# First tile's rows scaled and projected before the other tiles' in a hybrid attention/GLA/PEER step

### Which function is being tuned?

```python
h = rms_norm(x, g_norm_mix)                 # x * rsqrt(mean(x*x) + 1e-6) * g, rows of 1024
z = h @ w_in                                # 1024 x 4368; split into qa, ka, va, qb, kb, vb, gb, lr, gates
ya = sliding_window_attention(rope(qa), rope(ka), va, sinks)
yb = gated_linear_attention(qb, kb, vb, log_sigmoid(lr @ w_gate_up + b_gate) / 16, gb)
x = x + (sigmoid(ga) * (ya @ w_a) + sigmoid(gr) * (yb @ w_b)) @ w_out
h = rms_norm(x, g_norm_ffn)                 # PEER: 8 heads, top 16 of 128 x 128 experts each
x = x + sum_k softmax(score_k) * gelu(u[e_k] . h) * v[e_k]
y = rms_norm(x, g_norm_final)
```

### What does the change do?

VectorE scales tile A's rows before it copies the turned norm vectors, and multiplies A's turned halves by the gain before it scales B's rows. TensorE turns A, projects A's keys and values, and only then turns B and C and projects them. The identity matrix is loaded on the SP queue behind A's rows instead of on GpSimd's queue, and the loads of B's and C's rows are issued behind the key/value weights. The bank order follows.

```diff
     jobs = [("gvecT", "v")]
-    jobs += [(f"hT{t}.{half}", "v") for t in (A, B) for half in range(2)] + [("kv0", "a")]
-    jobs += [("hT2.0", "v"), ("hT2.1", "v"), ("kv1", "a"), ("kv2", "a")]
+    jobs += [("hT0.0", "v"), ("hT0.1", "v"), ("kv0", "a")]
+    jobs += [(f"hT{t}.{half}", "v") for t in (B, C) for half in range(2)] + [("kv1", "a"), ("kv2", "a")]
...
         def _(sp):
             sp.dma_start(x[:, A, :], x_prompt[0, 0:128, :]).then_inc(x_in[A], 16)
-            sp.dma_start(x[:, B, :], x_prompt[0, 128:256, :]).then_inc(x_in[B], 16)
-            sp.dma_start(xc[0:SAMP, :], x_sample.rearrange("b t d -> (b t) d")).then_inc(x_in[C], 16)
-            sp.dma_start(xc[SAMP:SAMP + META, :], meta_tokens).then_inc(x_in[C], 16)
+            sp.dma_start(cst[:, 0:P], cst_in[:, 0:P]).then_inc(ident_landed, 16)
             for unit, i, last in UNITS:
...
                 for dst, src in unit_dmas(unit):
                     sp.dma_start(dst, src).then_inc(unit_landed[i], 16)
+                if unit == "kv":
+                    sp.dma_start(x[:, B, :], x_prompt[0, 128:256, :]).then_inc(x_in[B], 16)
+                    sp.dma_start(xc[0:SAMP, :], x_sample.rearrange("b t d -> (b t) d")).then_inc(x_in[C], 16)
+                    sp.dma_start(xc[SAMP:SAMP + META, :], meta_tokens).then_inc(x_in[C], 16)
...
         def _(pool):
-            pool.dma_start(cst[:, 0:P], cst_in[:, 0:P]).then_inc(ident_landed, 16)
-
             unit_ready(pool, "q")
...
             turn_normed(A)
-            turn_normed(B)
             for t in TILES:
                 unit_ready(pe, "kv")
                 need(pe, f"hT{t}.1")
                 rows_of("kv", f"kv{t}", t, 0, 256 + RANK)
                 if t == A:
+                    turn_normed(B)
                     turn_normed(C)
...
             dve.memset(eps, EPS).then_inc(eps_ready, 1)
 
-            bank = drains("gvecT")
-            release(dve.tensor_copy(gT[:, :], bank[:, 0:19]), "gvecT")
-            need(dve, "gvecT")
-
...
             norm(A)
+            bank = drains("gvecT")
+            release(dve.tensor_copy(gT[:, :], bank[:, 0:19]), "gvecT")
+            need(dve, "gvecT")
+            keep_normed(A)
             norm(B)
-            keep_normed(A)
             norm(C)
             keep_normed(B)
             keep_normed(C)
```

### Where does the old version spend its time?

How to read it: one execution, slowest core, us unless ns; L and a number is a source line. 1 busy time by engine, 2 the same in 40 slices (tenths; PEclk the granted TensorE clock), 3 DMA queues, 4 the chain that set the end, 5 groups by cost and what they waited for, 6 DMA issues and landing times.

```text
span 964.0 us, 13022 instructions
## 1 busy us (share of the span) xinstructions
PE 732.3 (76%) x4618; PEld 379.3 (39%) x4618; DVE 591.5 (61%) x1472; ACT 383.5 (40%) x1175; POOL 297.2 (31%) x317
## 2 busy tenths in 40 slices
PE   6999989999999777766756666765766766766664
PEld 4777777576676323212312312311411411211121
DVE  2121463473656988766787667777766766754454
ACT  2141433332244544436574334335334334333344
POOL 3100010203232533433343343333333433333330
PEclk9999999999999877955775855756855855555555
DMA  9832228727999999999999999999999999999994
GB/s 332 292 128 88 88 88 256 274 66 279 421 425 422 426 426 426 426 426 427 426 426 428 425 427 427 426 427 423 427 426 426 426 426 427 427 425 428 425 426 173
DMA packets 67671, 347.39 MB, mean 360 GB/s; under 512 B 8932, under 2 KB 14151, under 8 KB 30727
## 3 DMA queue, kind: packets, MB, share of 16 engines
q0 software_dynamic: 42352, 306.16, 75.7%
q1 hardware_dynamic: 25120, 40.34, 12.3%
q10 hardware_dynamic: 134, 0.08, 0.0%
HBM read 344.03 MB, written 3.54 MB: 361 GB/s over the span
## 4 chain that ended last, share of the span: by engine, by line
DMA 43%; PE 34%; DVE 11%; ACT 6%; issue 5%; POOL 0%; ACTq 0%; DVEq 0%; POOLq 0%
DMA uv<-in_peer_uv,idx 42%; PE ps L708 10%; PE ps L1134 5%; DVE uv L2041 4%; PE ps L818 3%; PE ps L1147 3%; PE ps L1058 2%; PE ps L1112 2%; PE ps L700 1%; PE ps L799 1%; ACT wz L1456 1%; ACT acts L1453 1%; ACT L1445 1%; ACT acts L1445 1%; DMA gvec<-in_g_gla_norm 1%
## 5 line engine op out<-in xcount | busy, mean ns | idle before, releaser
L2041 DVE CUSTOM_DVE_ANT_0 uv<-ps,uv 128x1024 f32<-128x1024 f32 x288 | 350.7, 1222 | 188.5 <-DMA uv<-in_peer_uv,idx 160.8
L669 POOL DMA_INDIRECT uv<-in_peer_uv,idx x288 | 274.6, 953 | 460.0 <-PE ps L1134 397.1
L1134 PE MATMUL ps<-uv,wz 128*32 128x256 f32 x2304 | 265.6, 548 | 197.4 <-ACT wz L1456 196.8
L1445 ACT ACTIVATE acts<-dots 128x1 f32<-128x1 f32 x288 | 58.1, 202 | 364.7 <-DVE dots L2041 364.4
L1134 PEld LDWEIGHTS ps<-uv,wz 128*32 128x32 f32 x2304 | 54.0, 129 | 375.1 <-ACT wz L1456 352.1
L708 PE MATMUL ps<-hT,ring 128*128 128x256 f32 (+2 forms) x512 | 123.0, 399 | 0.0
L708 PEld LDWEIGHTS ps<-hT,ring 128*128 128x128 f32 x512 | 96.2, 190 | 22.4 <-issue 1.0
L1456 ACT ACTIVATE wz<-cst,acts 128x32 f32<-128x32 f32 x288 | 92.6, 322 | 9.4
L1453 ACT ACTIVATE acts<-acts,wT 128x1 f32<-128x1 f32 x288 | 84.8, 295 | 9.4
L1112 PE MATMUL ps<-hla,e 128*128 128x512 f32 x160 | 76.5, 568 | 9.6 <-DVE dots L2041 8.5
L1112 PE MATMUL ps<-hlb,e 128*128 128x512 f32 x128 | 72.3, 663 | 0.0
(11 more groups left out here) (338 smaller groups left out, 715.6 us busy)
## 6 DMA issues: line engine op xcount, KB each, us to landing
ring<-in_w_in SPq DMA_DIRECT2D x8, 2048.0 KB, 8.5
uv<-in_peer_uv,idx POOLq DMA_INDIRECT x288, 20.2
tslot<-in_w_out SPq DMA_DIRECT2D x2, 2048.0 KB, 20.0
ring<-in_w_peer_q SPq DMA_DIRECT2D x2, 2048.0 KB, 18.1
tslot<-in_w_branch_a SPq DMA_DIRECT2D x2, 1024.0 KB, 10.2
tslot<-in_w_branch_b SPq DMA_DIRECT2D x1, 2048.0 KB, 16.9
ring<-in_w_out SPq DMA_DIRECT2D x1, 2048.0 KB, 8.8
tslot<-in_w_peer_q SPq DMA_DIRECT2D x1, 2048.0 KB, 8.3
```

The source lines that it names most:

```text
L669: pool.indirect_dma_start(uv[s][:, :], None, peer_uv, bass.IndirectOffsetOnAxis(ap=idx[:, u, at:at + 1], axis=0)).then_inc(uv_landed[s], 16)
L1134: ins = pe.matmul(ps[32 * c:32 * c + 32, bank, c0:c0 + 256], wz[q % NS], uv[s][:, D + 256 * c:D + 256 * c + 256], start=opens, stop=True, ...
L1445: act.activation(acts[:, 0, s:s + 1], dots[:, s:s + 1], ACT.Gelu).then_inc(gelu_done, 1)
L2041: dve.tensor_tensor_reduce(u, rows, u, 1.0, 0.0, ALU.mult, ALU.add, dots[:, s:s + 1]).then_inc(dotted, 1)
```

### How long did it take before?

| | before |
|---|---|
| time, median of 3 | 964.89 us (964.72 to 964.95) |
| profiled execution, its own time | 966.01 us |
| its span | 964.0 us |
| TensorE busy | 732.3 us (76%) |
| VectorE busy | 591.5 us (61%) |
| ScalarE busy | 383.5 us (40%) |
| chain that ended last | DMA 43%, TensorE 34%, VectorE 11%, ScalarE 6%, issue 5% |
| DMA, 11.2 to 17.1 us | 406 to 414 GB/s |
| DMA, 60 to 100 us | 117 GB/s |
| DMA, 235 to 260 us | 422 GB/s |

### What was predicted before the run?

The prediction took the first 26 us to be bound by a chain of waits through TensorE alone. Terms of -1.25 us (earlier turn) and +0.85 us (idle gap) summed to -0.4 us, giving 964.5 us, range 963.5 to 965.7.

### Did it help?

New time over old: 1.0016, so close to no change.

| | before | changed |
|---|---|---|
| time, median (range), 22 executions each | 965.54 us (964.72 to 967.51) | 967.02 us (965.21 to 969.82) |
| ratio to before, 95% interval | 1 | 1.0016 (1.0009 to 1.0023) |
| span of the profiled execution | 964.0 us | 966.1 us |
| first turn of A starts | 9.45 us | 7.06 us |
| three key/value projections end | 25.45 us | 25.69 us |

The change makes the kernel slower by 0.16%, clear of the measurement's uncertainty. The 22 executions of before include the three of the table further up; their median is 965.54 us, 0.65 us above that of the three.

The account below looks back on a forecast made before the run.

Parts of the forecast that it names:

- within 0.2%: Whole kernel: no measurable change, chance 0.93; faster by over 0.2% had 0.04, slower by over 0.2% had 0.03.
- Scaling A's rows first gains 1.25 us: First 26 us: with A's rows ready by about 7 us, its turn starts near 8.2 instead of 9.45 us.
- The norm vectors' landing is a gate that the change leaves alone: Start of the kernel: the norm vectors' DMA stays the gate, and the new DMA order was expected to leave it.
- A's gain multiply, no longer covered by B's turn, leaves TensorE idle for 0.85 us: Between A's turn, ending at 10.05 us, and its projection, starting near 10.9: 0.85 us idle added.
- The sum: First 26 us: -1.25 us for the earlier turn plus 0.85 us for the idle gap, -0.4 us.
- the strongest way to slower: Gap between turn and projection puts off full rate, some seven more projection matmuls run slow: adds about 1.2 us, to 965.7.
- the unbroken rate: TensorE's first projections: full rate comes as long after the first turn as before, gaining another estimated 0.1 us.
- Nothing after 26 us changes: After the first 26 us: whatever these give is carried to the end, and nothing multiplies it.
- The new order of the loads brings no loss: B's rows land behind the weights near 10 us, long before their turn at 15; nothing later waits on the order.
- The 15.9 us of work from the first turn on: TensorE's turns and projections from 9.45 to 25.4 us: work unchanged at 15.9 us.

### Why was the prediction wrong?

The prediction gave 964.5 us, 963.5 to 965.7, and no measurable change. Measured were 967.02 us against 965.54, slower by 0.16% with an interval of 0.09 to 0.23%. The size stayed inside the forecast "within 0.2%"; the time lay outside the range, and the small gain of 0.4 us was a loss of 1.5. Of the distance in the absolute time, 0.65 us come from the starting point: the forecast was built on three executions of the kernel before at 964.89 us, and over 22 its median is 965.54.

- **Scaling A's rows first gains 1.25 us: right.** VectorE's order changed alone, with all else as before, had A's turn begin 0.27 us after that of the norm vectors instead of 1.52, and its projections ended 1.18 us earlier than those of a kernel of the old order whose norm vectors had landed at the same time. It took 964.78 us against 965.78 (ratio 0.9992); the interval, 0.9982 to 1.0001, just includes no change.
- **The norm vectors' landing is a gate that the change leaves alone: not settled, and it misled.** It differed from profile to profile, from below 6.4 to 7.8 us. The profile of the kernel before happened to be the latest, 1.1 us behind the changed one's, so the two profiles laid side by side show a loss of only 0.24 us in the front, where like landings show 1.16 us. In two of the changed kernels' profiles the vectors came so early that A's scaled rows were the last to arrive, by 0.3 us.
- **A's gain multiply, no longer covered by B's turn, leaves TensorE idle for 0.85 us: right in size (0.86 us), wrong in price.** This is the step that failed. The sum took the gap as 0.85 us and put what it does to TensorE's rate at nothing: the full rate was to come as long after the first turn as before. The main cause of the outcome is that it did not: with the idle gap behind A's turn the full rate came later, so that A's projection ran 6.29 us instead of 4.04. Without a gap the matmuls fell from 661 ns to 393 some 4.3 to 5.8 us after the first turn (four kernels, one profile each); with a gap of 0.86 to 1.45 us it took 6.2 to 9.0 us (four kernels). Counted from the start of A's projection, behind the gap, it was 3.3 to 5.3 us, as if the gap had made the wait for the full rate begin again. Filling the gap in the changed kernel with nine useless transposes let the slow matmuls end at about 12.8 us, where two profiles of the same front with the gap have 14.5 and 13.1; A's projection took 4.71 us and ended 0.55 us earlier, though it started 1.03 us later. The nearest two of these readings (5.8 and 6.2, 12.8 and 13.1) are no further apart than the reading allows (about 0.3 us either way), so the direction rests on the eight profiles together, and the size differs from execution to execution. The prediction had named this as the strongest way to slower and priced it at 1.2 us; the front gives 1.5 us (+1.1 against the -0.4 of the sum). The fault was to give the unbroken rate the likelier place.
- **Nothing after 26 us changes: wrong.** The 193 us behind the projections did stay the same to 0.1 us. But TensorE waits 1.4 us for the first list of experts at about 217 us, and in the profiled execution of the changed kernel the granted clock fell from 1.00 to 0.50 just after that wait and stayed there for 3.4 us, so that 32 matmuls took 8.55 us instead of 7.00 and the third gather and all behind it, which wait for them, started later. Three matmuls put into the wait kept the clock at 1.00 and the 32 at 7.02 us, and the time was 966.55 us, ratio 1.0005 (0.9996 to 1.0014), with none of 11 executions above 967.6, where the unfilled kernel had 8 of 22 above 968.1. The intervals of the two overlap. In the kernel before, the same fill changed nothing measurable (ratio 0.9995, 0.9986 to 1.0004).
- **The new order of the loads brings no loss: right.** With the loads put back and the rest of the change kept, the kernel took 968.84 us against 965.47, ratio 1.0020 (1.0008 to 1.0032), so the loss is not theirs. B's rows were not late in the changed kernel: they were scaled by 13.3 us and turned at 16.1. What was missed is that the weights, which landed at about 10.7 us in two profiles, are a second gate for a projection that could start at 9.8.

The sum that the runs give for the front, against the old order with the norm vectors landed alike: -1.3 us for scaling first, +0.86 us for the gap, and +1.4 us for some nine further matmuls at the slow rate (A's projection takes 6.29 us against 4.25, less the 0.6 us that the turns of B and C gain at the full rate) make, with 0.1 us of small differences, about +1.1 us. The list wait adds about 1.7 us in a part of the executions. In the times, with that wait filled in both kernels, the changed one took 966.55 us and the one before 965.67: 0.9 of the 1.5 us are then the front's, but the ranges overlap and the shares are not fixed more closely. The 15.9 us of work from the first turn on are 16.0 by the trace (9.45 to 25.45 us), which changes nothing.

The granted clock reads 1.00 in the first 26 us of every profile, though the matmuls show the half rate by their 661 ns; at the list wait it reads 0.50 where they are slow. The durations and the spacing (0.46 us apart, later 0.24) decide in the first case. The Trainium skill ("TensorE: Matmul & The Clock Gate", section "What's actually happening") says that the throttled state is the default and that activity releases it; the matmuls of all eight profiles agree, slow first and fast later. The same page, section "HAM oscillation — how this bites in real kernels", describes waits between groups of matmuls after which TensorE is throttled again. The clock of 0.50 behind the wait for the list agrees in kind only: the waits described there last about 3 to 5 us, this one 1.4. Nor is its length alone the reason, as in the same execution two longer waits, of 1.75 us before 113 us and 1.88 us before 138 us, left the clock at 1.00.

Open: why the wait for the list costs the clock in some executions and not in others. It did so in three of the four changed kernels' profiles that left the wait as it was, and in neither profile with the old turn order and no fill; with one profile each this is no proof that the change makes it more frequent. The three are also those whose projections ended last (25.69, 26.91 and 26.97 us; the others by 25.45 us at the latest), so it may hang on when the wait comes; no run varied that alone. The times don't separate it: above 968 us lay 8 of 22 executions of the changed kernel and none of the 22 of the kernel before beside it, but they hold the front's loss as well, and beside the later kernels 3 of 33 and 3 of 23 executions of the kernel before lay above 968 us too.

### What carries over to other kernels?

Work that was moved ahead on TensorE at the start of this kernel would have paid only if it had stayed joined to what follows: a gap of 0.9 us between the first turn and the first projection made that projection 2 us longer, of which the later turns gave back 0.6. Look for what covered a dependent step on another engine before taking it away (here B's turn covered A's gain multiply), and take the half of a reordering that fills idle time without opening new: in the medians VectorE's order alone gave -1.0 us (with an interval that just includes zero), the whole +1.5 us. When two profiles differ in when a DMA landed, set the stages against that landing before adding up a loss.

### What did the runs show of the hardware that was not expected?

A wait of 1.4 us followed by about 1 us of eight small matmuls was enough for TensorE to lose the full rate for some 3.4 us (granted clock 0.50, matmuls of 634 ns instead of 379), in three of the six profiles that left this wait unfilled; the other waits in the 193 us ahead of it left the clock at 1.00, two of 1.75 and 1.88 us among them. And the landing of the norm vectors, four DMAs of 0.5 to 4 KB issued by 2.3 us, moved between 6.4 or less and 7.8 us over the eight profiled executions, which moves the first turn by about as much as the change cost.
